# Hybrid decoder layer on 8 cores: in the last token tile the reciprocal comes ahead of the last weighing, and the third of four output pieces is finished by ScalarE and GpSimd

## The chip, the cores and the metric

The kernel runs on all 8 cores of one Trainium2 chip. The time is the device time in microseconds of the slowest core. The kernel before was timed in 3 runs, with a median of 616.18 us (615.91 to 617.25). Engines are called by the profile's names: PE (TensorE), DVE (VectorE), ACT (ScalarE), POOL (GpSimd) and SP (SyncE, which here only issues DMAs).

## The reference, cut to what matters

One layer takes a residual stream of 4 sequences of 2048 tokens by 2048 channels, and 16 meta tokens ahead of each sequence. Cut to its skeleton:

```
hn = rms_norm(h, pre_norm_w)
z  = hn @ w_in + b_in                        # 5 groups of 1024 columns
y_lru  = rg_lru(conv4(z_lru)) * silu(g_lru)  # gated linear recurrence over time
y_conf = conformer_conv(u_conf) * silu(g_conf)
y  = concat([y_lru, y_conf]) @ w_out
h  = h + rms_norm(y, post_norm_w)            # y * rsqrt(mean(y*y) + eps) * w
```

The change concerns the last line alone. For a row y of 2048 channels the output is `x + (y * w) * r`, where `r = 1 / sqrt(sum(y*y)/2048 + eps)` is one number per token. It is known only when all 2048 channels of the token have been computed and squared.

## The kernel before, in words

Every core owns 1024 tokens of one sequence and keeps its weights and activations in its own SBUF; nothing is exchanged between cores. The kernel is written by engine: each engine has one program, a fixed list of instructions in the order of the code, and waits on semaphores (`e.wait_ge`) that instructions of other engines raise when they end (`.then_inc`). There is no scheduler; an engine that waits holds up everything that is behind it in its list. The long first part (normalisation, input projection, convolutions, recurrence, conformer branch) is untouched by the change.

The last stage is the output projection. It has 8 token tiles of 128 tokens; tile i has four pieces (`dsl` 0 to 3) of 512 channels, each in a PSUM bank of its own. PE computes a piece in 16 matmuls (L612). Then, for each piece:

- ACT squares it out of PSUM and sums along the row (L845, then a read of the accumulator that raises `a_osq`);
- DVE weighs it: `outt = psum * npost` (the function `weigh`, L1205), which raises `v_on`.

When the four sums of a tile are there, DVE adds them (L1218) and forms `sum/2048 + eps` (L1220), ACT takes the root (L848), DVE the reciprocal (L1224, raising `v_rs2`), and DVE finishes the four pieces: `outt = outt * r + x` (the function `finish`, L1211, raising `v_res`), where `x` is the residual tile `xe`, loaded long before. The fourth weighing is written between L1220 and the reciprocal. SP waits for each `v_res` in turn (L1371) and issues a DMA of 256 KB from the finished piece to HBM (L1372); at the very end it waits for all of them (L1375, L1376). ACT has nothing after its last root. The last instruction of POOL is a weight load issued some 100 us before the end.

Of the kernel before, what the change touches and what calls it, by code (L numbers as in the profile page):

```python
# [9 lines left out]
ALU = mybir.AluOpType  # L10
AF = mybir.ActivationFunctionType
# [20 lines left out]
    "d_vd0 d_vd1 d_vp0 d_vp1 d_vp2 d_vp3 "  # L32
    "p_iota p_xcb "
    "v_set v_sd v_rs v_hb v_tr v_v v_vh v_vfix v_xp v_xfix v_xc v_i v_u v_hin v_hst v_scan v_yl v_c "
    "v_mu v_msq v_var v_sub v_cn v_pw v_tot v_sd2 v_rs2 v_res v_xlz "
    "a_lam a_sq a_sd a_tr a_ub a_ubh a_r a_i a_m2 a_a a_m a_g a_gc a_c2 a_ln a_rstd a_s "
    "a_osq a_sd2 "
    "t_tr t_ub t_ua t_ubh t_uah t_xp t_xo t_g t_gc t_cv t_ga t_gx t_c31 t_sq t_pw t_op"
# [99 lines left out]
def build_program():  # L138
# [39 lines left out]
    with stack:  # L178
        S = Sems()
# [7 lines left out]
        def place(name, dims, dt, off=None):  # L187
            n = int(np.prod(dims)) * (2 if dt == BF16 else 4)
            if off is None:
                off = at[0]  # L190
                at[0] = off + (n + 31) // 32 * 32
            assert off % 4 == 0 and off + n <= SB_BYTES, (name, off, n)
            t = nc.alloc_sbuf_tensor_at(name, [128] + list(dims), dt, offset=base + off)
            return t.ap()
# [73 lines left out]
        XE = [place("xe%d" % i, (D,), F32, hnt0 + i * 16384) for i in range(2)]  # L268
        OUTT = [place("outt%d" % i, (D,), F32, hnt0 + 8192 + i * 16384) for i in range(2)]
# [18 lines left out]
        ORS = [vcol("osq", 7 * i + 6) for i in range(8)]  # L288
# [7 lines left out]
        d_xe = [S.d_xe0, S.d_xe1]  # L296
# [339 lines left out]
        def _(e):  # L636
# [201 lines left out]
            for i in range(8):  # L838
                for dsl in range(4):
                    e.wait_ge(S.t_op, 4 * i + dsl + 1)  # L840
                    if i == 0 and dsl == 0:
                        e.wait_ge(S.v_yl, 8)
                    else:
                        e.wait_ge(S.a_osq, 4 * i + dsl)
                    e.activation(out=JK2, in_=PSB[(i % 2) * 4 + dsl], func=AF.Square,  # L845
                                 accum_out=OSQ[i][:, dsl:dsl + 1]).then_inc(S.a_osq, 1)
                e.wait_ge(S.v_sd2, i + 1)
                e.activation(out=OSD[i], in_=OSD[i], func=AF.Sqrt).then_inc(S.a_sd2, 1)  # L848


        @block.vector
        def _(e):
# [111 lines left out]
            for j in (3, 4):  # L964
                i = 13 + 2 * (j - 3)
# [231 lines left out]
            def weigh(i, dsl):  # L1197

                sl = slice(512 * dsl, 512 * dsl + 512)
                e.wait_ge(S.a_osq, 4 * i + dsl + 1)  # L1200
                if i == 0 and dsl == 0:
                    e.wait_ge(S.d_npost, 16)
                if i >= 2 and dsl == 0:
                    e.wait_ge(d_out[i % 2], 64 * (i // 2))
                e.tensor_tensor(out=OUTT[i % 2][:, sl], in0=PSB[(i % 2) * 4 + dsl], in1=NPOST[:, sl],  # L1205
                                op=ALU.mult).then_inc(S.v_on, 1)

            def finish(i, dsl):
                sl = slice(512 * dsl, 512 * dsl + 512)
                e.wait_ge(S.v_on, 4 * i + dsl + 1)  # L1210
                e.scalar_tensor_tensor(out=OUTT[i % 2][:, sl], in0=OUTT[i % 2][:, sl], scalar=ORS[i],  # L1211
                                       in1=XE[i % 2][:, sl], op0=ALU.mult, op1=ALU.add).then_inc(S.v_res, 1)

            for i in range(8):
                for dsl in range(3):
                    weigh(i, dsl)
                e.wait_ge(S.a_osq, 4 * i + 4)
                e.tensor_reduce(out=OTOT[i], in_=OSQ[i], axis=AX.X, op=ALU.add).then_inc(S.v_tot, 1)  # L1218
                e.wait_ge(S.v_tot, i + 1)
                e.tensor_scalar(out=OSD[i], in0=OTOT[i], scalar1=1.0 / D, scalar2=EPS, op0=ALU.mult,  # L1220
                                op1=ALU.add).then_inc(S.v_sd2, 1)
                weigh(i, 3)
                e.wait_ge(S.a_sd2, i + 1)
                e.reciprocal(out=ORS[i], in_=OSD[i]).then_inc(S.v_rs2, 1)  # L1224
                e.wait_ge(S.v_rs2, i + 1)
                e.wait_ge(d_xe[i % 2], 16 * (i // 2 + 1))
                for dsl in range(4):
                    finish(i, dsl)


        @block.gpsimd
        def _(e):
            def load_win(q):
                if q >= 10:
                    sem, v = win_free(S, win_prev(q))
                    e.wait_ge(sem, v)
                e.dma_start(out=WIN[win_slot(q)], in_=win_d[WIN_COL[q]]).then_inc(d_win[win_slot(q)], 16)  # L1237

            def load_wout(cc):
                e.dma_start(out=WOUT[cc], in_=wout_d[cc * 128:(cc + 1) * 128, :]).then_inc(d_wout[cc // 4], 16)  # L1240

            def cast_xc(own, j, t):
                t0, n = (OT if own else PT)[t]
                e.wait_ge(S.v_xc, chain_n(own, j, t))
                e.tensor_copy(out=(XCBO if own else XCBP)[:, t0:t0 + n],  # L1245
                              in_=(XO if own else XP)[:, t0:t0 + n]).then_inc(S.p_xcb, 1)

            def taps(g4):
                if g4 >= 2:
                    e.wait_ge(S.t_c31, g4 - 1)  # L1250
                e.dma_start(out=DG[g4 % 2], in_=taps_d[g4].rearrange("p (a b) -> p a b", b=16)).then_inc(d_dg[g4 % 2], 16)

            e.iota(iota_i, pattern=[[1, 128]], base=0, channel_multiplier=-1).then_inc(S.p_iota, 1)
            e.iota(iota_b, pattern=[[16, 8], [0, 16]], base=0, channel_multiplier=-1).then_inc(S.p_iota, 1)
            e.wait_ge(S.d_vecs, 16)
            load_win(0)
            e.wait_ge(S.d_x0, 16)
            load_win(1)
            for q in range(2, NWIN):
                e.wait_ge(d_win[q - 2], 16)  # L1260
                load_win(q)
            e.wait_ge(S.d_x0, 48)
            for q in range(NWIN, 10):
                load_win(q)
            e.dma_start(out=wga, in_=wga_d).then_inc(S.d_wga, 16)
            e.dma_start(out=wgx, in_=wgx_d).then_inc(S.d_wgx, 16)
            e.dma_start(out=dg4, in_=dg4_d).then_inc(S.d_dg4, 16)
            for q in range(10, 22):
                if q in (10, 12, 14):
                    e.wait_ge(d_x[(q - 10) // 2], 64)  # L1270
                if q == 19:
                    e.wait_ge(S.v_hb, 17)
                    e.wait_ge(S.a_sq, 17)
                    taps(0)
                    taps(1)
                load_win(q)
            for j in range(8):
                if j > 0:
                    cast_xc(True, j - 1, 0)
                    cast_xc(True, j - 1, 1)  # L1280
                if j < 7:
                    taps(2 * j + 2)
                load_win(23 + 2 * j)
                cast_xc(False, j, 0)
                cast_xc(False, j, 1)
                cast_xc(False, j, 2)
                load_win(22 + 2 * j)
                if j < 7:
                    taps(2 * j + 3)
            e.wait_ge(S.t_xp, 24)  # L1290
            for ci in range(8):
                e.dma_start(out=PW[ci], in_=pw_d[ci * 128:(ci + 1) * 128, :]).then_inc(S.d_pw, 16)

            cast_xc(True, 7, 0)
            cast_xc(True, 7, 1)
            load_win(38)
            load_win(39)
            e.wait_ge(S.t_sq, 1)
            load_wout(0)
            load_wout(1)  # L1300
            e.wait_ge(S.t_cv, 40)
            load_wout(2)
            load_wout(3)
            e.wait_ge(S.t_gx, 40)
            load_wout(4)
            e.wait_ge(S.t_gc, 6)
            load_wout(5)
            for m in range(4):
                e.wait_ge(S.t_gc, 2 * (3 + m) + 2)
                load_wout(6 + m)  # L1310
                if m < 3:
                    e.wait_ge(S.t_t1, 2 * m + 2)
                    load_wout(10 + 2 * m)
                    load_wout(11 + 2 * m)


        @block.sync
        def _(e):
# [49 lines left out]
            for i in range(8):  # L1368
                for dsl in range(4):
                    sl = slice(512 * dsl, 512 * dsl + 512)  # L1370
                    e.wait_ge(S.v_res, 4 * i + dsl + 1)  # L1371
                    e.dma_start(out=out_q[i, :, sl], in_=OUTT[i % 2][:, sl]).then_inc(d_out[i % 2], 16)  # L1372
                if i < 6:
                    e.dma_start(out=XE[i % 2], in_=xo_q[i + 2]).then_inc(d_xe[i % 2], 16)
# [91 lines left out]
```

## Time and profile before

| | |
|---|---|
| median of 3 runs | 616.18 us (615.91 to 617.25) |
| span of the profiled execution (core 0, its slowest) | 615.3 us |
| spans of its 8 cores | 609.6 to 615.3 us |
| PE busy | 575.8 us, 94% of the span |
| DVE busy | 340.3 us, 55% |
| ACT busy | 295.5 us, 48% |
| POOL busy | 85.8 us, 14% |

The span runs from the first to the last instruction of the slowest core. It is the profiled execution's own time that the profile gives; the median of the runs is 0.9 us above it. The last matmul of the slowest core ends some 8 us before the span does, and everything that the change touches lies in these 8 us, between the last squares and the last DMA. A timeline row gives the start and the length of an instruction, or, with "x4", from the start of the first to the end of the last of four like ones.

### The profile page before, as it was taken

The page shows a single profiled execution, that of the slowest core. Times are in us where ns is not written, and L with a number is a line of the kernel's source. Part 1 is how long each engine was busy: PE and PEld are TensorE (multiplying, and loading weights), DVE is VectorE, ACT ScalarE, POOL GpSimd, SP SyncE. Part 2 cuts the span into 40 slices and gives each one's busy share as a digit, 9 for nine tenths or more (in the row PEclk, how much of TensorE's full clock was granted, in tenths as well). Part 3 has the DMA queues.
Part 4 walks back from the last instruction along what each step waited for, and adds up shares of the span by engine and source line. Part 5 has one row for each costly group of instructions (what it writes and reads, how often), then busy time and mean ns, then how long its engine had stood idle before and what let it go on. Part 6 is the DMA issues. An engine that isn't in the chain of part 4 may idle for free.

```text
span 615.3 us, 10932 instructions; the slowest of 8 cores (609.6 to 615.3 us)
## 1 busy us (share of the span) xinstructions
PE 575.8 (94%) x3815; PEld 317.3 (52%) x3872; DVE 340.3 (55%) x500; ACT 295.5 (48%) x450; POOL 85.8 (14%) x129
## 2 busy tenths in 40 slices
PE   4579899999999999999999999995999999999994
PEld 1567755555455555555565555542554444444442
DVE  4256455551124586878778686849327515344443
ACT  2349475651124757575766757337983004121211
POOL 1102001000102132231314131620210000000000
PEclk9999989999999999999999999997999999999998
DMA  8998999954899454444444452599997303444542
GB/s 182 235 225 232 229 225 236 229 108 88 150 182 157 79 105 79 78 77 79 77 78 81 80 97 55 82 163 167 163 157 161 135 1 126 148 138 136 159 160 93
DMA packets 30407, 83.57 MB, mean 136 GB/s; under 512 B 11249, under 2 KB 11377, under 8 KB 26993
## 3 DMA queue, kind: packets, MB, share of 16 engines
q0 software_dynamic: 11952, 43.52, 42.2%
q1 hardware_dynamic: 18402, 39.34, 21.1%
q8 instruction: 33, 0.54, 0.4%
q14 instruction: 20, 0.16, 0.1%
HBM read 115.82 MB, written 10.55 MB: 205 GB/s over the span
## 4 chain that ended last, share of the span: by engine, by line
PE 85%; DMA 7%; DVE 3%; issue 3%; ACT 2%; DVEq 0%; SPq 0%; ACTq 0%
PE ps L339 50%; PE ps L612 18%; DMA xs<-xo 7%; PE ps L603 4%; PE ps L467 4%; PE ps L494 3%; PE ps L330 2%; PE ps L477 1%; PE ps L481 1%; DVE c L1145 1%; PE ps L551 1%; PE ps L563 1%; ACT sprime L823 0%; DVE hnb L889 0%; DVE ip L1042 0%
## 5 line engine op out<-in xcount | busy, mean ns | idle before, releaser
L339 PE MATMUL ps<-hnt,win 128*128 128x512 bf16 (+3 forms) x1455 | 263.5, 335 | 16.7 <-ACT yc L805 6.6
L339 PEld LDWEIGHTS ps<-hnt,win 128*128 128x128 bf16 x1488 | 128.7, 99 | 130.6 <-issue 21.9
L845 ACT ACTIVATE jk<-ps 128x512 bf16<-128x512 f32 x32 | 19.1, 596 | 109.1 <-PE ps L612 108.8
L339 PE MATMUL ps<-hntp,win 128*128 128x346 bf16 (+2 forms) x576 | 66.0, 266 | 1.5 <-issue 1.3
L612 PE MATMUL ps<-wout,yl 128*128 128x512 bf16 x251 | 59.6, 379 | 0.3
L612 PE MATMUL ps<-wout,yc 128*128 128x512 bf16 x250 | 59.5, 379 | 0.3
L339 PEld LDWEIGHTS ps<-hntp,win 128*128 128x128 bf16 x576 | 42.8, 97 | 22.3 <-issue 1.7
L1205 DVE TENSOR_TENSOR outt<-ps,npost 128x512 f32<-128x512 f32 x32 | 22.0, 689 | 45.5 <-ACT jk L845 45.1
L1237 POOL DMA_DIRECT2D win<-w_in_r x36 | 19.2, 535 | 191.6 <-PE ps L339 114.3
L642 ACT ACTIVATE jk<-xs 128x2048 bf16<-128x2048 f32 (+1 forms) x17 | 32.4, 1906 | 20.8 <-DMA xs<-xo 18.7
L889 DVE SCALAR_TENSOR_TENSOR hnb<-xs,vecs,npre 128x2048 bf16<-128x2048 f32 (+1 forms) x17 | 39.9, 2350 | 1.8
L612 PEld LDWEIGHTS ps<-wout,yl 128*128 128x128 bf16 x256 | 25.1, 98 | 30.2
L612 PEld LDWEIGHTS ps<-wout,yc 128*128 128x128 bf16 x256 | 25.0, 98 | 30.3
L1245 POOL CAST xcbp<-xmp 128x346 bf16<-128x346 f32 (+1 forms) x24 | 30.9, 1289 | 24.3 <-DVE xmp L1022 24.1
L902 DVE SCALAR_TENSOR_TENSOR v<-ps,vecs,sg 128x512 bf16<-128x512 f32 x16 | 11.9, 748 | 37.5 <-PE ps L339 35.7
L467 PE MATMUL ps<-xl,dg__59 128*128 128x346 bf16 (+2 forms) x153 | 30.4, 336 | 0.4
L776 ACT ACTIVATE csq<-c 128x512 f32<-128x512 f32 x16 | 10.1, 630 | 38.7 <-DVE c L1088 38.7
L741 ACT ACTIVATE rp<-ps,vecs 128x346 f32<-128x346 f32 (+1 forms) x24 | 13.2, 549 | 30.5 <-DVE vecs L1051 16.6
L603 PE MATMUL ps<-st,pw 128*128 128x512 bf16 x126 | 27.7, 379 | 0.1
L339 PE MATMUL ps<-hnt,wine 128*128 128x512 bf16 x124 | 27.4, 379 | 0.2
L330 PE MATMUL ps<-ident,hnb 128*128 128x128 bf16 (+1 forms) x272 | 19.1, 227 | 8.1 <-DVE hnb L889 7.6
L657 ACT ACTIVATE sg<-ps,vecs 128x512 f32<-128x512 f32 x16 | 10.9, 687 | 32.8 <-PE ps L339 28.8
(129 smaller groups left out, 710.4 us busy)
## 6 DMA issues: line engine op xcount, KB each, us to landing
win<-w_in_r POOLq DMA_DIRECT2D x36, 512.0 KB, 8.6
dg<-taps POOLq DMA_DIRECT2D x16, 640.0 KB, 8.0
xs<-xo SPq DMA_DIRECT2D x8, 1024.0 KB, 12.6
xs<-xp SPq DMA_DIRECT2D x8, 1024.0 KB, 16.1
wout<-w_out POOLq DMA_DIRECT2D x16, 512.0 KB, 11.6
xe<-xo SPq DMA_DIRECT2D x8, 1024.0 KB, 5.7
out<-outt SPq DMA_DIRECT2D x32, 256.0 KB, 2.4
vd<-v SPq DMA_DIRECT2D x8, 264.0 KB, 9.5
```

Of the source, the lines that this page charges most:

```text
L330: ins = e.transpose(out=PST[TB + k // 8][:, k % 8, 0:n], in_=HNB[i % 3][0:n, k * 128:(k + 1) * 128], identity=ident[0:n, 0:n])
L339: ins = e.matmul(out, lhsT=WIN[win_slot(q)][:, k, :], rhs=rhs(k), start=(k == 0), stop=(k == KT - 1))
L467: ins = e.matmul(b[:, 0:n], lhsT=dg4[:, j * 4 + k, :], rhs=XL[j % 2][:, o + k:o + k + n], start=(k == 0), stop=(k == 3))
L494: ins = e.matmul(PSB[5][:, 128 * i:128 * i + 128], lhsT=DG[g4 % 2][:, 40 * i + 8 * m:40 * i + 8 * m + 8, :].rearrange("p a b -> p (a b)"), ...
L603: ins = e.matmul(PSB[PW_BANK[m % 8]], lhsT=PW[ci][:, co * 128:(co + 1) * 128], rhs=ST[:, ci, 4 * hh:4 * hh + 4, :].rearrange("p a b -> p ( ...
L612: return e.matmul(PSB[(i % 2) * 4 + dsl], lhsT=y[:, cc % 8, i * 128:(i + 1) * 128], rhs=WOUT[cc][:, dsl * 512:(dsl + 1) * 512], start=(cc ...
L642: e.activation(out=JK[0:n, :], in_=XS[i % 4][0:n, :], func=AF.Square, accum_out=SQ[i]).then_inc(S.a_sq, 1)
L845: e.activation(out=JK2, in_=PSB[(i % 2) * 4 + dsl], func=AF.Square, accum_out=OSQ[i][:, dsl:dsl + 1]).then_inc(S.a_osq, 1)
L889: e.scalar_tensor_tensor(out=HNB[i % 3][0:n, :], in0=XS[i % 4][0:n, :], scalar=RS[i], in1=NPRE[0:n, :], op0=ALU.mult, op1=ALU.mult).then_i ...
L1205: e.tensor_tensor(out=OUTT[i % 2][:, sl], in0=PSB[(i % 2) * 4 + dsl], in1=NPOST[:, sl], op=ALU.mult).then_inc(S.v_on, 1)
L1237: e.dma_start(out=WIN[win_slot(q)], in_=win_d[WIN_COL[q]]).then_inc(d_win[win_slot(q)], 16)
L1245: e.tensor_copy(out=(XCBO if own else XCBP)[:, t0:t0 + n], in_=(XO if own else XP)[:, t0:t0 + n]).then_inc(S.p_xcb, 1)
```

## The change

In tile 7 alone four things are different.

- DVE takes the reciprocal before the fourth weighing instead of after it, finishes pieces 0 and 1, then weighs piece 3, then finishes piece 3. It no longer finishes piece 2.
- ACT gets one instruction at the end of its list: a copy with a scale, `outt * r`, on piece 2 (128x512 float32, in place), which waits for the reciprocal and for the weighing of piece 2.
- POOL gets one instruction at the end of its list: `outt + xe` on piece 2 (128x512 float32, in place), which waits for that copy.
- SP issues piece 2 when POOL is done, and piece 3 when DVE has finished its 31st piece.

```
 ACT, at the end of its list
+            e.wait_ge(S.v_rs2, 8)
+            e.wait_ge(S.v_on, 31)
+            e.activation(out=OUTT[1][:, 1024:1536], in_=OUTT[1][:, 1024:1536], func=AF.Copy,
+                         scale=ORS[7]).then_inc(S.a_fin, 1)
 DVE
-                weigh(i, 3)
+                if i < 7:
+                    weigh(i, 3)
                 e.wait_ge(S.a_sd2, i + 1)
                 e.reciprocal(out=ORS[i], in_=OSD[i]).then_inc(S.v_rs2, 1)
                 e.wait_ge(S.v_rs2, i + 1)
                 e.wait_ge(d_xe[i % 2], 16 * (i // 2 + 1))
-                for dsl in range(4):
-                    finish(i, dsl)
+                if i < 7:
+                    for dsl in range(4):
+                        finish(i, dsl)
+                else:
+                    finish(7, 0)
+                    finish(7, 1)
+                    weigh(7, 3)
+                    finish(7, 3)
 POOL, at the end of its list
+            e.wait_ge(S.a_fin, 1)
+            e.wait_ge(d_xe[1], 64)
+            e.tensor_tensor(out=OUTT[1][:, 1024:1536], in0=OUTT[1][:, 1024:1536], in1=XE[1][:, 1024:1536],
+                            op=ALU.add).then_inc(S.p_res, 1)
 SP
-                    e.wait_ge(S.v_res, 4 * i + dsl + 1)
+                    if i == 7 and dsl == 2:
+                        e.wait_ge(S.p_res, 1)
+                    elif i == 7 and dsl == 3:
+                        e.wait_ge(S.v_res, 31)
+                    else:
+                        e.wait_ge(S.v_res, 4 * i + dsl + 1)
                     e.dma_start(out=out_q[i, :, sl], in_=OUTT[i % 2][:, sl]).then_inc(d_out[i % 2], 16)
```

DVE's list in the last tile, before (ps4 to ps7 hold the four pieces, vecs_43 the small per-token numbers, outt1_119 the output tile, xe1_117 the residual; brackets name the semaphores waited for):

```order
L1205 TENSOR_TENSOR outt1_119<-ps6,npost_120 128x512 [waits s_a_osq]
L1218 TENSOR_REDUCE vecs_43<-vecs_43 128x1 [waits s_a_osq]
L1220 TENSOR_SCALAR vecs_43<-vecs_43 128x1 [waits s_v_tot]
L1205 TENSOR_TENSOR outt1_119<-ps7,npost_120 128x512 [waits s_a_osq]
L1224 RECIPROCAL vecs_43<-vecs_43 128x1 [waits s_a_sd2]
L1211 SCALAR_TENSOR_TENSOR outt1_119<-outt1_119,vecs_43,xe1_117 128x512 [waits s_v_rs2,s_d_xe1,s_v_on]
L1211 SCALAR_TENSOR_TENSOR outt1_119<-outt1_119,vecs_43,xe1_117 128x512 [waits s_v_on] x3
```

The same place in DVE's list now:

```order
L1209 TENSOR_TENSOR outt1_119<-ps6,npost_120 128x512 [waits s_a_osq]
L1222 TENSOR_REDUCE vecs_43<-vecs_43 128x1 [waits s_a_osq]
L1224 TENSOR_SCALAR vecs_43<-vecs_43 128x1 [waits s_v_tot]
L1229 RECIPROCAL vecs_43<-vecs_43 128x1 [waits s_a_sd2]
L1215 SCALAR_TENSOR_TENSOR outt1_119<-outt1_119,vecs_43,xe1_117 128x512 [waits s_v_rs2,s_d_xe1,s_v_on]
L1215 SCALAR_TENSOR_TENSOR outt1_119<-outt1_119,vecs_43,xe1_117 128x512 [waits s_v_on]
L1209 TENSOR_TENSOR outt1_119<-ps7,npost_120 128x512 [waits s_a_osq]
L1215 SCALAR_TENSOR_TENSOR outt1_119<-outt1_119,vecs_43,xe1_117 128x512 [waits s_v_on]
```

The weighing of ps7 has moved behind the second finish, and one of the four finishes is gone. On SP, which issues the output DMAs, the end of the list before was:

```order
L1374 DMA xe0_116<-xo 128x2048
L1372 DMA out<-outt1_119 128x512 [waits s_v_res] x4
L1374 DMA xe1_117<-xo 128x2048
L1372 DMA out<-outt0_118 128x512 [waits s_v_res] x4
L1372 DMA out<-outt1_119 128x512 [waits s_v_res] x4
L178 UNCONDITIONAL_BRANCH [waits s_d_out0,s_d_out1]
```

And now:

```order
L1394 DMA xe1_117<-xo 128x2048
L1392 DMA out<-outt0_118 128x512 [waits s_v_res] x4
L1392 DMA out<-outt1_119 128x512 [waits s_v_res] x2
L1392 DMA out<-outt1_119 128x512 [waits s_p_res]
L1392 DMA out<-outt1_119 128x512 [waits s_v_res]
L178 UNCONDITIONAL_BRANCH [waits s_d_out0,s_d_out1]
```

The number of DMAs and their order are the same; the third of the last tile now waits for POOL, and the fourth stands behind it.

## Rows read from the trace of the kernel before

**Rows 1.** The spans by core: us from first to last instruction, granted clock.
```profile
core 0: 615.3 us, clock 0.988
```

**Rows 2.** The chain that ended last, at the end: start us, us, what.
```profile
608.59 0.40 issue
...
609.05 0.55 issue
```

**Rows 3.** The timeline of the end: start us, us, engine line op out<-in xcount.
```profile
607.97 0.19 ACT L845 ACTIVATION_READ_ACCUMULATOR jk<-ps 128x1 f32 x1
608.27 0.16 DVE L1218 TENSOR_REDUCE vecs<-vecs 128x1 f32<-128x4 f32 x1 [2.76 <-ACT jk L845]
608.53 0.15 DVE L1220 TENSOR_SCALAR vecs<-vecs 128x1 f32<-128x1 f32 x1
608.78 0.20 ACT L848 ACTIVATE vecs<-vecs 128x1 f32<-128x1 f32 x1 [0.61 <-DVE vecs L1220]
608.99 0.69 DVE L1205 TENSOR_TENSOR outt<-ps,npost 128x512 f32<-128x512 f32 x1 [0.30 <-issue]
609.60 0.15 DVE L1224 RECIPROCAL vecs<-vecs 128x1 f32<-128x1 f32 x1
609.99 2.74 DVE L1211 SCALAR_TENSOR_TENSOR outt<-outt,vecs,xe 128x512 f32<-128x512 f32 x4 [0.24 <-DVE vecs L1224]
610.81 2.32 SPq L1372 DMA_DIRECT2D out<-outt  x4
...
612.80 0.33 SPq L1372 DMA_DIRECT2D out<-outt  x1
```

**Rows 4.** Groups of DVE instructions by line: count, busy us, mean ns, idle before.
```profile
L1211 DVE SCALAR_TENSOR_TENSOR outt<-outt,vecs,xe 128x512 f32<-128x512 f32 x32 | 21.9, 746 | 1.9 <-DVE vecs L1224 1.9
```

**Rows 5.** Windows of 1 us: engines' busy us, clock, DMA share, GB/s.
```profile
612.00:613.00 1.00, 0.00 (x0) 0.00 (x0) 0.73 (x2) 0.00 (x0) 0.00 (x0) 0.50 1.01 371
613.00:614.00 1.00, 0.00 (x0) 0.00 (x0) 0.00 (x0) 0.00 (x0) 0.00 (x0) 0.50 1.02 383
614.00:615.00 1.00, 0.00 (x0) 0.00 (x0) 0.00 (x0) 0.00 (x0) 0.00 (x0) 0.50 0.41 158
```

**Rows 6.** Groups of ACT instructions by line, and a table load among them.
```profile
L776 ACT ACTIVATE csq<-c 128x512 f32<-128x512 f32 x16 | 10.1, 630 | 38.7 <-DVE c L1088 38.7
...
L848 ACT ACT_TABLE_LOAD x1 | 1.3, 1283 | 0.6 <-DVE vecs L1220 0.6
```

**Rows 7.** ACT's timeline at 59 us: a root, then a copy (L651).
```profile
59.25 0.19 ACT L646 ACTIVATE vecs<-vecs 128x1 f32<-128x1 f32 x1
60.24 0.38 ACT L651 ACTIVATE hntp<-ps 128x256 bf16<-128x256 bf16 x1 [0.80 <-PE ps L330]
```

**Rows 8.** POOL's casts (L1245): duration ns min/median/max, first and last start.
```profile
L1245 POOL CAST xcbp<-xmp x24: 473/1336/2407, 184.9 to 389.6; 128x346 bf16<-128x346 f32 x16, 128x348 bf16<-128x348 f32 x8
L1245 POOL CAST xcbo<-xmo x16: 613/614/938, 198.3 to 399.4; 128x512 bf16<-128x512 f32 x16
```

**Rows 9.** POOL's timeline at its first cast.
```profile
184.85 0.47 POOL L1245 CAST xcbp<-xmp 128x348 bf16<-128x348 f32 x1 [0.35 <-DVE xmp L1022]
```

**Rows 10.** The timeline at 389 us: a POOL cast that starts inside a DVE product.
```profile
389.42 1.22 DVE L1037 TENSOR_TENSOR io<-io,xmo 128x1024 f32<-128x1024 f32 x1
...
389.63 1.34 POOL L1245 CAST xcbp<-xmp 128x346 bf16<-128x346 f32 x1 [1.32 <-DVE xmp L1022]
```

**Rows 11.** The timeline at 398 us: two POOL casts and their DVE neighbours.
```profile
398.56 0.75 DVE L1022 TENSOR_SCALAR xmo<-ps,vecs 128x512 f32<-128x512 f32 x1
...
398.65 0.61 POOL L1245 CAST xcbo<-xmo 128x512 bf16<-128x512 f32 x1 [1.50 <-DVE xmo L1022]
...
399.23 0.68 DVE L1076 TENSOR_TENSOR sums<-sums,c 128x512 f32<-128x512 f32 x1
...
399.45 0.94 POOL L1245 CAST xcbo<-xmo 128x512 bf16<-128x512 f32 x1 [0.18 <-DVE xmo L1022]
...
399.83 1.10 DVE L1079 TENSOR_TENSOR sums<-sums,csq 128x512 f32<-128x512 f32 x1
```

**Rows 12.** DVE's sums (L1079): duration ns min/median/max over 15.
```profile
L1079 DVE TENSOR_TENSOR sums<-sums,csq x15: 682/691/1097, 206.3 to 399.8; 128x512 f32<-128x512 f32 x15
```

More of the change, by code:

```diff
@@ L34 @@
     "v_set v_sd v_rs v_hb v_tr v_v v_vh v_vfix v_xp v_xfix v_xc v_i v_u v_hin v_hst v_scan v_yl v_c "
-    "v_mu v_msq v_var v_sub v_cn v_pw v_tot v_sd2 v_rs2 v_res v_xlz "
+    "v_mu v_msq v_var v_sub v_cn v_pw v_tot v_sd2 v_rs2 v_res p_res a_fin v_xlz "
     "a_lam a_sq a_sd a_tr a_ub a_ubh a_r a_i a_m2 a_a a_m a_g a_gc a_c2 a_ln a_rstd a_s "
```

## The prediction

> **What bounds the kernel now.** I read the spans of the cores first, then the chain of waits, the timeline of the last 8 us, the windows of 1 us, and last the groups of ACT and POOL instructions. Core 0 is the slowest with 615.3 us [rows 1]. That span is the time I work against; the median of the runs, 616.18, lies 0.9 above it, and I carry a difference in the span over to the runs as it is. On the chain the reader sees that behind the last matmul nothing runs beside anything else for long: square, sum, root, weighing, reciprocal, four finishes, DMA. In the timeline [rows 3]: the accumulator read ends at 608.16, DVE's sum starts at 608.27, the root ends at 608.98, the fourth weighing starts at 608.99, the reciprocal at 609.60, the first finish at 609.99; the four finishes end at 612.73, and the last DMA is issued at 612.80. From there to the end of the span, at 615.3, are 2.5 us for its transfer and the last waits.
>
> Two pauses stand out. DVE is idle from 608.59 until the weighing at 608.99, put down to "issue" [rows 2], that is to nothing that the profile shows; and the reciprocal comes 0.61 us behind the weighing, though the root that it needs has been there since 608.98 [rows 3]. So the weighing stands on the path ahead of the reciprocal. After that come four finishes of 0.75 us [rows 4], one start every (2.74 - 0.75)/3 = 0.66 us [rows 3].
>
> In the windows the DMA share is 1.01 and 1.02 from 612 to 614, at 371 and 383 GB/s [rows 5]: a piece of 256 KB takes about 0.69 us, as long as a finish, so the four transfers follow each other without a gap. What counts is therefore both when the first piece goes out and when the last does.
>
> **The change, step by step, on core 0's clock.** From the end of an ACT instruction to the dependent start on DVE are 608.27 - 608.16 = 0.11 us; from a finish's end (609.99 + 0.75 = 610.74) to its DMA issue at 610.81 are 0.07 us [rows 3, 4]. A further wait in front of an instruction I take at 0.06 us, an estimate from the stretch between reciprocal and first finish, where three waits lie in 0.24 idle us [rows 3].
>
> 1. Reciprocal: root's end 608.98 + 0.11 = 609.09 instead of 609.60, 0.51 us earlier. The pause of 0.40 us goes with it, wherever it comes from: DVE waits for the root in that time anyway.
> 2. Finish 0 as before 0.39 us behind the reciprocal: 609.48. Finish 1: 610.15 to 610.90. Weighing: starts 610.81, takes 0.69, ends 611.50 [rows 3]. Finish 3 needs its result; from the sum's end to its dependent instruction are 608.53 - 608.43 = 0.10 us [rows 3], so it could start at 611.61 and, alone, end at 612.36. Before, the last one ended at 612.73. So DVE saves 0.37 us: 0.51 by the earlier start, nothing by the number of large instructions behind the reciprocal (four as before, a weighing for a finish), and 0.14 lost because the last finish waits for the weighing just ahead of it.
> 3. ACT: the reciprocal ends at 609.24; 0.11 for the hand-over and 0.06 for the second wait give 609.41. A 128x512 float32 instruction from SBUF to SBUF takes 0.63 us [rows 6], so 610.04. A function can need a table load of 1.28 us [rows 6]; at 59 us a copy follows a root with none in front of it [rows 7], so I count none.
> 4. POOL: from the end of a DVE instruction (398.56 + 0.75 = 399.31) to the start of the cast that waits for it are 0.14 us [rows 11]; with a second wait 610.04 + 0.14 + 0.07 = 610.25. How long a two-input add of 512 elements takes no row shows. Alone a cast takes 473 ns for 346 to 348 elements and 613 ns for 512 [rows 8]: 0.85 ns an element and 176 ns fixed. From below the price is 0.61 us (one input), from above 2.41 us (the longest POOL row, mostly waiting). I take an element read twice: 0.176 + 2 x 0.437 = 1.05 us, which is nearer to the row alone than to the row that waited. The first cast took 0.47 us [rows 9], so I add nothing for a first use.
>
> The Trainium skill (GPSIMD Engine Reference, 3.1 Elementwise) gives 4497 ns for such an add of 2048 elements on POOL; a quarter of it, 1.12 us, as an estimate, would move the sum below by 0.07 us.
>
> 5. POOL against DVE. The rows show the two holding each other up. A cast that starts at 389.63, inside a DVE product of two SBUF tiles that ends at 390.64, takes 1.34 us instead of 0.47 and ends 0.33 us behind the product [rows 8, 10]. The other way round, at 399.45 a cast takes 0.94 us, and DVE's next sum of two SBUF tiles, begun at 399.83, takes 1.10 us instead of 0.69 and ends 0.54 us behind the cast's end at 400.39 [rows 11, 12]. Beside an instruction that reads PSUM (398.56) a cast takes its usual 0.61 [rows 11]. So they take turns. The add asks at 610.25, inside finish 1, which reads two SBUF tiles; it gets its turn at 610.90 and ends at 610.90 + 1.05 - 0.14 = 611.81 (0.14 is the part of the 0.47 that the waiting cast had behind it). Finish 3 asks at 611.61, waits, and ends at 611.81 + 0.54 + 0.06 (it is 0.06 longer than the sum of rows 12) = 612.41, only 0.05 later than alone.
>
> The Trainium skill (SBUF — State Buffer, Who interferes with whom) says that a VectorE instruction with two SBUF inputs contends with a GpSimd instruction that reads SBUF, and one with at most one does not. The trace agrees at the three places above; the weighing, which has one SBUF and one PSUM input, would by this rule pass unhindered, and no row here shows it beside POOL.
>
> 6. SP: piece 2 at 611.81 + 0.07 = 611.88, piece 3 at 612.41 + 0.07 = 612.48; an issue takes 0.33 us [rows 3], so the first does not hold up the second. Before, piece 3 went at 612.80: 0.32 us earlier. Pieces 0 and 1 go 0.5 us earlier, the transfers of pieces 2 and 3 follow each other 0.60 us apart as about before, so the 2.5 us behind the last issue stay.
>
> Sum: 0.51 - 0.14 - 0.05 = 0.32 us. Span 615.3 - 0.3 = 615.0; runs 616.18 - 0.32 = 615.9 us. No edit touches PE, whose last matmul has ended by then.
>
> With the bounds of the add: at 0.61 us and no meeting with DVE the last finish ends at 612.36, and the gain is 0.37 (615.8). At 2.41 us it ends at 610.90 + 2.41 - 0.14 = 613.17, finish 3 at 613.77, the issue is at 613.84: 1.04 us later than before (617.2).
>
> **The rivals.**
> - POOL is last (slower). If DVE gets the port for finish 3 before POOL has had its turn, the add starts at 612.36 and ends at 613.27; piece 2 goes at 613.34, and piece 3, finished long before, stands behind it on SP until 613.34 + 0.33 + 0.07 = 613.74: +0.94, 617.1 us. It decides from the point where POOL ends later than 612.80 - 0.40 - 0.07 = 612.33. For it: POOL has one instruction against three of DVE in this stretch. Against it: in rows 10 and 11 POOL came in at the first change of instruction on DVE. 0.13.
> - The weighing is held up too, as one of its inputs is in SBUF: it ends at 611.81 + 0.54 = 612.35, finish 3 runs from 612.45 to 613.20, the issue is at 613.27: +0.47, 616.65 us. Nothing in the trace excludes it, but the PSUM reader of rows 11 passed. 0.10.
> - The copy on ACT needs a table: 610.04 becomes 611.32, the add runs from 611.53 to 612.58, finish 3 ends at 612.58 + 0.60 = 613.18, issue 613.25: +0.45, 616.6 us. Rows 7 speak against it. 0.03.
> - The change moves work but not the end, because the last 0.3 us go to the transfers, which are saturated already [rows 5]: 616.2 us. Against it: the first two start 0.5 us earlier. 0.07.
>
> **How the numbers follow.** The forecast, with both ways of the add inside 615.7 to 616.0, has the remaining 0.67. All cases lie between 0.4 us faster and 1.0 us slower. About 0.2%, or 1.23 us, is what a measurement of this kernel can tell from no change, so every case, even the worst, counts as the same; what remains is scatter (the three runs span 1.34 us) or something that I don't see, with the worst case nearest to the bound: 0.04 faster, 0.90 same, 0.06 slower. The range takes half of that scatter, 0.67, below the best case (615.8) and above the weighing's case (616.65): 615.1 to 617.3, which also holds the slower rival's 617.1.
>
> **What would show it.** In the changed profile the reciprocal should start 0.11 us behind the root's end, and finish 0 about 0.4 us later. ACT's copy should take about 0.63 us with no table load in front. POOL's add should start inside finish 1 and end about 0.9 us behind it; if it takes 1.05 us in all it met nobody, if its row is near 1.56 us the turns are as I said. The finish behind the weighing should end near the root's end + 3.4 us. The weighing should take 0.69 us; longer, and the second rival is there. SP's last wait should be for DVE; if it is for POOL, the first rival is. I am wrong as a whole if the span changes by more than 1.2 us: then something outside the last 8 us has moved.

## The result: 0.6% slower, and a drain that the sum had not counted

The changed kernel takes 620.11 us (median of 4 runs, 619.76 to 620.3). The kernel before, over 4 runs, takes 616.71 us (615.91 to 617.25). The ratio is 1.006, with a 95% interval of 1.0045 to 1.0075: 3.7 us slower by that ratio (2.8 to 4.6), 3.4 by the two medians. In the ratios here and below, executions more than 1.5% above the fastest of their kernel are left out. The forecast was 615.9 us, in a range of 615.1 to 617.3, and gave 0.06 to slower by over 0.2%.

The profiled execution has core 7 as its slowest, with a span of 618.2 us. Its timeline at the end, which answers to [rows 3] (start us, us, engine line op out<-in xcount; L848 is the last root, L1229 the reciprocal, L851 ACT's copy, L1215 a finish, L1209 a weighing, L1328 POOL's add):

```profile
607.54 0.20 ACT L848 ACTIVATE vecs<-vecs 128x1 f32<-128x1 f32 x1 [0.61 <-DVE vecs L1224]
608.20 0.16 DVE L1229 RECIPROCAL vecs<-vecs 128x1 f32<-128x1 f32 x1 [0.75 <-ACT vecs L848]
608.51 0.72 ACT L851 ACTIVATE outt<-outt,vecs 128x512 f32<-128x512 f32 x1 [0.77 <-DVE vecs L1229]
608.60 1.41 DVE L1215 SCALAR_TENSOR_TENSOR outt<-outt,vecs,xe 128x512 f32<-128x512 f32 x2 [0.24 <-DVE vecs L1229]
609.42 2.67 SPq L1392 DMA_DIRECT2D out<-outt  x4
609.44 1.69 POOL L1328 TENSOR_TENSOR outt<-outt,xe 128x512 f32<-128x512 f32 x1 [148.67 <-ACT outt L851]
609.93 0.68 DVE L1209 TENSOR_TENSOR outt<-ps,npost 128x512 f32<-128x512 f32 x1
610.72 0.96 DVE L1215 SCALAR_TENSOR_TENSOR outt<-outt,vecs,xe 128x512 f32<-128x512 f32 x1
```

All DMAs are issued by 612.1 and the last instruction of DVE ends at 611.7, yet the span runs until 618.2. What lies in between shows in the waits of SP (line waited for: us, times, longest):

```profile
SPq L178 <- PEq L178: 4.2, 1, 4.2
SPq L1396 <- DMA out<-outt: 1.8, 1, 1.8
SPq L1387 <- POOL outt L1328: 0.7, 1, 0.7
SPq L1389 <- DVE outt L1215: 0.2, 1, 0.2
```

SP waits 1.8 us for the last transfer, as before, and then another 4.2 us at L178, the barrier with which every engine's list closes; before, that wait was 0.2. The name behind the arrow is PE, but PE had long been there (its drain, in the next rows, ends at 606.2). Asked for all that happens on line L178, the trace names the one that was late (op xcount: duration ns min/median/max, first and last start us):

```profile
L178 PEldq DRAIN  x1: 4075/4075/4075, 602.1 to 602.1; - x1
L178 ACTq DRAIN  x1: 736/736/736, 608.5 to 608.5; - x1
L178 POOLq DRAIN  x1: 8591/8591/8591, 609.4 to 609.4; - x1
L178 DVEq DRAIN  x1: 978/978/978, 610.8 to 610.8; - x1
L178 SPq DRAIN  x1: 7/7/7, 614.0 to 614.0; - x1
```

Every engine drains before it reports to the barrier: a drain is an entry of its list that ends only when the engine's work ahead of it has ended (ACT's ends 0.04 us behind the copy, DVE's 0.05 us behind the last finish). PE's, ACT's, DVE's and SP's drains are done at 614.0 at the latest. POOL's starts with its add at 609.4 and takes 8.59 us, so it ends at 618.0, and the program with it. The same query on the kernel before, and SP's wait at the barrier there:

```profile
L178 POOLq DRAIN  x1: 12277/12277/12277, 461.5 to 461.5; - x1
L178 PEldq DRAIN  x1: 4075/4075/4075, 603.3 to 603.3; - x1
L178 ACTq DRAIN  x1: 214/214/214, 608.8 to 608.8; - x1
L178 DVEq DRAIN  x1: 2441/2441/2441, 610.3 to 610.3; - x1
...
SPq L178 <- PEq L178: 0.2, 1, 0.2
```

There POOL's drain was long as well, 12.28 us, but it began at 461.5, with the last weight load (154 us before the end of the span, not some 100 as I had put it), and had ended more than 140 us before anybody asked for it. The change gave POOL a last instruction in the last 10 us of the program, and so carried the drain to the end of the path. So not everything that the change touches lies between the last squares and the last DMA.

To compare kernels whose slowest core differs, all times with a sign below are counted from the start of the last root on the slowest core (608.78 in [rows 3], 607.54 above), from the traces; the end of the kernel before is given over its eight cores:

| kernel | reciprocal | POOL's late instruction: start, us | last DMA issue | POOL's closing drain: start, us | end of the span |
|---|---|---|---|---|---|
| before | 0.82 | none | 4.02 | -147, 12.28 | 6.4 to 6.5 |
| changed | 0.66 | 1.90, 1.69 | 4.22 | 1.88, 8.59 | 10.70 |

The end has moved by 4.2 to 4.3 us, which is within the interval of the ratio. The last DMA is issued 0.20 us later, not 0.32 us earlier as predicted. So two things are to be explained: the 4 us of the drain, and a forecast that missed by 0.5 us in the part that it did count.

### The profile page after: what moved, and what is told of

Its sections match the earlier page's. It is cut to its first block, busy times and chain, and to the rows that moved or that the text cites. A ratio compares the mean times of both kernels' runs of the same rounds, so it can differ in the third digit from the quotient of the medians.

```text
span 618.2 us, 10993 instructions; the slowest of 8 cores (613.0 to 618.2 us)
## 1 busy us (share of the span) xinstructions
PE 577.6 (93%) x3872; PEld 317.0 (51%) x3872; DVE 339.8 (55%) x499; ACT 297.0 (48%) x451; POOL 87.5 (14%) x130
## 3 DMA queue, kind: packets, MB, share of 16 engines
q0 software_dynamic: 11952, 43.52, 42.1%
## 4 chain that ended last, share of the span: by engine, by line
PE 87%; DMA 4%; DVE 4%; issue 2%; ACT 2%; DVEq 0%; SPq 0%; ACTq 0%; POOLq 0%
PE ps L339 52%; PE ps L612 18%; PE ps L603 4%; PE ps L467 4%; PE ps L494 3%; PE ps L330 2%; DMA win<-w_in_r 2%; DMA xs<-xo 1%; DVE hnb L893 1%; PE ps L477 1%; PE ps L481 1%; DVE c L1149 1%; PE ps L563 1%; PE ps L551 1%; ACT sprime L823 0%
## 5 line engine op out<-in xcount | busy, mean ns | idle before, releaser
L339 PE MATMUL ps<-hnt,win 128*128 128x512 bf16 (+2 forms) x1488 | 266.9, 335 | 15.9 <-ACT yc L805 6.6
L1209 DVE TENSOR_TENSOR outt<-ps,npost 128x512 f32<-128x512 f32 x32 | 22.0, 689 | 45.1 <-ACT jk L845 45.0
L467 PE MATMUL ps<-xl,dg__59 128*128 128x512 bf16 (+2 forms) x160 | 31.9, 338 | 0.0
L823 ACT ACTIVATE sprime<-c,vecs 128x128 bf16<-128x128 f32 x64 | 25.5, 482 | 0.0
```

Source lines behind the costliest of these rows:

```text
L339: ins = e.matmul(out, lhsT=WIN[win_slot(q)][:, k, :], rhs=rhs(k), start=(k == 0), stop=(k == KT - 1))
L467: ins = e.matmul(b[:, 0:n], lhsT=dg4[:, j * 4 + k, :], rhs=XL[j % 2][:, o + k:o + k + n], start=(k == 0), stop=(k == 3))
L823: e.activation(out=SP_[:, g, :], in_=C[:, g, :], func=AF.Silu, bias=vcol("lnbP", g), scale=vcol("lnwP", g)).then_inc(S.a_s, 1)
```

## The experiments

My theory was that POOL's closing drain sets the end, and that its length comes from what POOL did before the add. The rivals were that the loss lies in the hand-overs between DVE, ACT, POOL and SP, that a longer POOL list costs the time wherever it stands, and, for the drain's length, that it goes with the last instruction or is one fixed price.

**DVE instead of POOL adds piece 2.** POOL's add and its two waits are taken out; between DVE's weighing and its last finish stands:

```
                     weigh(7, 3)
+                    e.wait_ge(S.a_fin, 1)
+                    e.tensor_tensor(out=OUTT[1][:, 1024:1536], in0=OUTT[1][:, 1024:1536], in1=XE[1][:, 1024:1536],
+                                    op=ALU.add).then_inc(S.p_res, 1)
                     finish(7, 3)
```

> The changed kernel, but DVE and not POOL adds piece 2 (between the weighing and the last finish); ACT still scales it. Theory (the closing drain of POOL sets the end): POOL's list ends with its weight loads again, its drain lies at 460 us and is hidden, and the end follows the last DMA. Counted from the start of the last root, reciprocal +0.66, finishes +1.06 and +1.73, weighing +2.39, add +3.06, last finish +3.7 to +4.5, DMA issue +4.55, end about +6.9 instead of +6.4 before and +10.7 in the changed kernel: 617.2 us, 0.5 slower than before. Rival (the loss lies in the new order and the hand-overs between DVE, ACT and SP): it stays near 620.

There is no ratio for it: two of its four runs took 615.65 (the profiled one) and 615.22 us, the other two 660.7 and 723.6; the kernel before has a median of 614.85 us on the same chip. In its trace POOL's drain is back at 460 us and SP waits 0.2 us at the barrier:

```profile
SPq L1395 <- DMA out<-outt: 1.7, 1, 1.7
SPq L1386 <- DVE outt L1240: 0.8, 1, 0.8
SPq L1388 <- DVE outt L1215: 0.3, 1, 0.3
SPq L178 <- PEq L178: 0.2, 1, 0.2
```

The last issue comes at +4.41 and the end at +6.77, 0.3 us behind the kernel before. Without the POOL instruction the 4 us are gone; the new order, with the add as a fifth large instruction on DVE, stays a small loss in the trace.

**An unused add on POOL, late.** The kernel before, with this at the end of POOL's list:

```
+            e.wait_ge(S.v_rs2, 8)
+            e.tensor_tensor(out=RO[:, 0:512], in0=RO[:, 0:512], in1=RO[:, 512:1024], op=ALU.add).then_inc(S.p_res, 1)
```

> The kernel before, with one POOL add of 128x512 float32 on a tile that nobody reads, behind the last reciprocal; no engine waits for it. Theory: POOL's drain begins when this add has been issued, about 1.1 us behind the start of the last root, and takes 8.6 us, so the end comes at +9.9 instead of +6.4: about 620.1 us. Rival (the loss comes from DVE waiting for the port and from SP waiting for POOL): nothing waits here, only DVE's finishes are held up once, by at most 0.6 us: 616.7 to 617.3.

It is 1.0058 of the kernel before (1.0034 to 1.0082), although nobody waits for the add. Its timeline, its drain and SP's wait at the barrier:

```profile
607.30 0.15 DVE L1224 RECIPROCAL vecs<-vecs 128x1 f32<-128x1 f32 x1
607.61 1.26 POOL L1316 TENSOR_TENSOR ro<-ro 128x512 f32<-128x512 f32 x1 [147.88 <-DVE vecs L1224]
607.70 3.71 DVE L1211 SCALAR_TENSOR_TENSOR outt<-outt,vecs,xe 128x512 f32<-128x512 f32 x4 [0.24 <-DVE vecs L1224]
...
L178 POOLq DRAIN  x1: 8157/8157/8157, 607.6 to 607.6; - x1
...
SPq L178 <- PEq L178: 2.3, 1, 2.3
```

The drain ends at +9.25 and the span at +9.48, where the theory had +9.9 with an add stretched to 1.7 us. POOL started 0.09 us ahead of DVE's first finish here, so the add shows its own length, 1.26 us, and DVE pays: the four finishes take 3.71 us instead of 2.74, as the first one waits for the add to end. That puts the last DMA issue at +4.99, and still the end follows the drain.

**The same add, one tile earlier.** `e.wait_ge(S.v_rs2, 7)` in place of 8.

> As the kernel with the unused POOL add, but the add stands behind the reciprocal of the tile before, some 13.8 us earlier. Theory: the drain ends about 4 us before the last root and is hidden: 616.7 us, as before. Rival (POOL's longer list or a late POOL instruction as such costs the time, wherever the drain lies): about 620.

Measured: 0.9999 (0.9986 to 1.0013). The drain has the same length, but lies at 593.9 to 602.1:

```profile
L178 POOLq DRAIN  x1: 8161/8161/8161, 593.9 to 593.9; - x1
...
SPq L178 <- PEq L178: 0.2, 1, 0.2
```

The end is at +6.43. So it is neither the instruction nor the longer list but the place of the drain in time.

**A tiny last instruction.** As the unused late add, but `e.memset(RO[:, 0:1], 0.0)`.

> The kernel before, with one POOL fill of 128x1 (0.1 us) behind the last reciprocal, for which nobody waits. The late add of 128x512 had a closing drain of 8.16 us, 6.9 us beyond the add's end. Theory (a drain after DMAs costs 6.9 us behind whatever POOL did last): the drain is about 7.0 us, and the end lies about 8.3 us behind the start of the last root. Rival (its length goes with the size of the last instruction): under 1 us, end at +6.4.

```profile
608.07 0.10 POOL L1316 MEMSET ro<- 128x1 f32 x1 [147.85 <-DVE vecs L1224]
...
L178 POOLq DRAIN  x1: 6979/6979/6979, 608.1 to 608.1; - x1
...
SPq L178 <- PEq L178: 1.9, 1, 1.9
```

A fill of 0.10 us is followed by a drain of 6.98 us, and the span ends at +8.29, as the theory had it (one run, 616.85 us, where the kernel before has a median of 614.92 us on the same chip). Take the instruction's own length and the 0.01 to 0.03 us by which the drain's record starts ahead of it from the drain, and there remain 6.87 us behind the fill, 6.87 behind the unused add (8.16 - 1.26 - 0.03) and 6.87 behind the changed kernel's add (8.59 - 1.69 - 0.03). The rest does not depend on the last instruction.

**A drain of POOL's own, earlier.** The changed kernel with one line ahead of POOL's wait for ACT:

```
+            e.drain()
             e.wait_ge(S.a_fin, 1)
```

> The changed kernel, with a drain of POOL's own put behind its last weight load, 150 us before the end. Theory A (a drain of POOL has a length of its own behind a compute instruction): the closing one still takes 8.6 us, 620.1. Theory B (the drain pays for the DMAs that POOL has issued since the one before it; the drain at the program's start, with only small fills before it, takes 0.18 us): the early one takes about 12 us unseen, the closing one well under 2.5 us, the end follows the last DMA at +6.6: 616.9 us.

Measured: 0.9998 (0.9978 to 1.0019). The 4 us are gone with the add, ACT's copy and SP's waits all left in place. The early drain (L1326) and the closing one (L178):

```profile
L1326 POOLq DRAIN  x1: 11990/11990/11990, 459.5 to 459.5; - x1
...
L178 POOLq DRAIN  x1: 1794/1794/1794, 608.7 to 608.7; - x1
...
SPq L178 <- PEq L178: 0.2, 1, 0.2
```

The closing drain now ends 0.06 us behind the add (1.79 - 1.70 - 0.03). Of the two, theory B holds: the drain pays for what POOL has issued since the drain before it.

**The early drain ahead of the last 16 weight loads.** The same line put before `e.wait_ge(S.t_sq, 1)` and the loads of `w_out`.

> The changed kernel, with POOL's own drain put before its last 16 weight loads instead of behind them. Theory A (the closing drain pays per DMA issued since the drain before: 6.9 us for some 83, so 0.08 each): 16 x 0.08 = 1.3 us beyond the add's end, end at +5.1 behind the root by POOL, so set by the last DMA at +6.7. Theory B (one fixed price as soon as any DMA stands in between): 6.9 us beyond the add's end, end at +10.7.

```profile
L178 POOLq DRAIN  x1: 3112/3112/3112, 609.1 to 609.1; - x1
```

The closing drain takes 3.11 us, 1.38 beyond the add's end. POOL issues 83 DMAs in all (the page's list of DMA issues: 36 + 16 + 16 + 4 + 8 and three single ones). With 83, 16 and 0 of them since the last drain, it stays 6.87, 1.38 and 0.06 us beyond the last instruction: (6.87 - 0.06)/83 = 0.082 and (1.38 - 0.06)/16 = 0.083 us for each. The price grows with what has been issued; one fixed price would have given 6.87 here too. What is counted the runs do not tell apart: the last 16 loads are 19.3% of the DMAs, and also of the packets of POOL's queue (2304 of 11952) and of its bytes (8.4 of 43.5 MB). The end is set by the last DMA again, at +6.69 (one run, 615.44 us).

These figures hold for DMAs that had landed long before. A drain that starts with a load still under way is longer: the 12.28 us before and the 11.99 us of the early drain are more than 6.87 and the 0.53 us of the last issue. On all eight cores of the kernel before, that drain ends 3.7 us behind the last packet of POOL's queue; why that is less than 6.87 stays open.

**Where DVE's pause sits.** The pause of 0.40 us [rows 2], which I had counted as gone, is in the changed profile behind the root; its chain of waits reads (start us, us, what):

```profile
607.54 0.21 ACT vecs L848
607.75 0.03 issue
607.78 0.02 DVEq L1228
607.80 0.40 issue
608.20 0.17 DVE vecs L1229
```

The reciprocal starts 0.46 us behind the root's end instead of the 0.11 of a hand-over. Counted in the trace from 0, with the waits, the pause stands ahead of entry 1211 of DVE's list in both kernels, which was the last weighing and is now the reciprocal. So I moved the list by six entries that do nothing useful, in the kernel before:

```
+            for k in range(6):
+                e.memset(vecs[:, 460 + k:461 + k], 0.0)
             e.memset(vcol("eps"), EPS).then_inc(S.v_set, 1)
```

> The kernel before, with 6 fills of 128x1 added to DVE's list near its start. DVE's pause of 0.40 us stood at the 1211th recorded entry of its list in the kernel before (the last weighing) and at the same entry in the changed one (the reciprocal). Theory (the pause belongs to a place in the list): it moves 6 entries up, to the weighing of piece 2, where DVE has slack; the last weighing starts 0.3 us earlier, at -0.1 from the last root's start instead of +0.21, the reciprocal at +0.5, the end at +6.1 instead of +6.4. Rival (the pause belongs to the last tile's end, for instance to PE having stopped): nothing changes. The time itself, 0.3 us or 0.05%, will lie within what can be measured.

The end of its timeline (L1207 the weighings, L1226 the reciprocal):

```profile
601.76 0.69 DVE L1207 TENSOR_TENSOR outt<-ps,npost 128x512 f32<-128x512 f32 x1 [3.11 <-ACT jk L845]
604.86 0.16 DVE L1220 TENSOR_REDUCE vecs<-vecs 128x1 f32<-128x4 f32 x1 [2.41 <-ACT jk L845]
605.13 0.15 DVE L1222 TENSOR_SCALAR vecs<-vecs 128x1 f32<-128x1 f32 x1
605.23 0.69 DVE L1207 TENSOR_TENSOR outt<-ps,npost 128x512 f32<-128x512 f32 x1
605.84 0.15 DVE L1226 RECIPROCAL vecs<-vecs 128x1 f32<-128x1 f32 x1
```

The last weighing starts 0.10 us behind the start of the instruction ahead of it instead of 0.46 [rows 3], and the weighing of piece 2 has an idle time of 3.11 us ahead of it, where it is 2.76 in the trace of the kernel before. The pause has gone where DVE has slack. Counted in this trace, a pause of 0.40 to 0.42 us behind a wait that is already met, with DVE idle, stands ahead of the recorded entries 443, 955 and 1211 of DVE's list, which are 512 and 256 apart; ahead of entry 699, between them, the gap is 0.41 us too, but there DVE was still busy with the instruction before. The pauses at 443 and 1211 are there in the kernels before and after too, as 0.40 us. The reciprocal starts at +0.47, the last DMA issue comes at +3.67 instead of +4.02, and the end at +6.15. The time is 0.9983 of the kernel before (0.9964 to 1.0003): not told apart from it, as the 0.3 us would not be.

**Both: the early drain and the six entries, in the changed kernel.**

> The changed kernel with POOL's drain behind its last weight load and the 6 fills on DVE. Theory: the closing drain is hidden as in the run with two drains and the pause goes, so that the reciprocal starts at +0.3 behind the root's start instead of +0.66, the last DMA issue comes at +3.9 instead of +4.2 and the end at +6.3 instead of +6.7. Rival on the pause: end at +6.7. Either way within 0.1% of the kernel before.

The reciprocal starts at +0.30, the last issue comes at +3.87, the end at +6.32, all as the theory had them. The time is 0.9978 of the kernel before (0.9957 to 0.9999), where 0.1% at most had been expected. By the traces the last issue comes 0.15 us earlier than before, and the end lies at +6.3 to +6.5 over the eight cores, against +6.4 to +6.5; the rest of that ratio nothing in the last 8 us explains, and I leave it as scatter. Its reciprocal is 0.17 us earlier than that of the kernel with the six entries alone, but its last DMA is issued 0.20 us later. With both side costs taken out, the change has nothing to show against the old division of the work: the medians of the two on the same chip are 614.08 and 613.93 us.

## Why the prediction was wrong, step by step

- **The end behind the last DMA.** The sum took "2.5 us for its transfer and the last waits" behind the last issue, and looked at POOL only through SP's wait for piece 2. That POOL has to drain before the program can end had no term, and no rival had it: this is the step that failed. The end lies 6.48 us behind the last issue instead of 2.5, set by a drain that ends 6.87 us behind POOL's add. "All cases lie between 0.4 us faster and 1.0 us slower" was wrong for the same reason. The sign of being "wrong as a whole", a span that changes by more than 1.2 us, came up (2.9 us), but its reading failed: what moved lies behind the last matmul. The row was there to be read in the kernel before: a drain of 12.28 us, hidden. The term itself held: in the run with two drains the end is 2.47 us behind the last issue.
- **Step 1, the pause.** "The pause of 0.40 us goes with it, wherever it comes from: DVE waits for the root in that time anyway." It did not run beside the wait; it came behind it. The reciprocal was 0.16 us earlier and not 0.51. The run with six more entries shows that the pause belongs to a place in DVE's list; the places found are 256 and 512 entries apart. The Trainium skill (Runtime: NRT & Kernel Launch, Instruction fetch mechanics) says that an engine's instructions are fetched in blocks of 256, and that crossing a boundary is mostly hidden. The spacing agrees; the pause here is 0.40 us in the open. In the trace a packet of 8 KB on an instruction queue starts 0.67 us behind the start of entry 1211, before (609.66) and with the six entries (602.43); before, one also starts 0.66 us behind entry 1083, ahead of which DVE stood still for 0.24 us where the same step of the last tile took 0.04. That the pause is a fetch is argued from this, not shown.
- **Step 3, ACT.** The copy took 0.72 us, not 0.63, and had no table load: right in kind.
- **Step 4, POOL's price.** 1.05 us was too little. Alone, the add takes 1.26 us (the unused one). The quarter of the Trainium skill's figure (GPSIMD Engine Reference, 3.1 Elementwise), 1.12 us, was nearer than my estimate; the trace is 0.14 us above it.
- **Step 5, POOL and DVE taking turns.** Borne out, with the add's true price put in: finish 1 ends at +2.48, and 2.48 + 1.26 - 0.14 gives 3.60; the add ends at 1.90 + 1.69 = 3.59. The last finish ends 0.55 us behind the add (611.68 against 611.13), where 0.54 + 0.06 was forecast. The weighing passed in 0.68 us while the add ran, as the rule of the Trainium skill has it (SBUF — State Buffer, Who interferes with whom), which no row could show before.
- **Step 6, SP.** POOL's piece did not hold up the last one: SP waited last for DVE. The last issue came 0.52 us later than predicted (+4.22 against +3.70): 0.35 from the pause and 0.21 from the add, less 0.05 in the hand-over to the last finish. The copy's 0.09 cost nothing, since the add had to wait for finish 1 anyway.
- **The rivals.** POOL was not last on SP, the weighing was not held up, and no table was loaded. "The change moves work but not the end" came nearest in the time once the drain is out of the way (0.9998), but not by its mechanism: the last issue itself came 0.20 us later than before, and no gain was lost to the transfers.

## What to carry to other kernels

The end of a program is the latest of all engines' ends, and an engine that looks idle can have a closing cost that nothing shows until it stops being hidden: before giving such an engine work in the last microseconds, read its drain in the trace. Where POOL has issued many DMAs and is to help at the end, let it drain right behind the last of them, where nobody waits; here that took the loss away (0.9998) and gave no gain. And a pause that the profile puts down to nothing may belong to a place in an instruction list; it should not be booked as a gain until a run has moved it.

## What the runs showed of the hardware

- With the DMAs landed long before, POOL's drain took 0.06 us behind its last instruction with no DMA issued since the drain before, 1.38 with 16, and 6.87 with 83: 0.08 us for each DMA of some 0.5 MB, whatever the last instruction was (0.10, 1.26 or 1.69 us). Whether it goes by DMAs, packets or bytes is open.
- It is still paid 134 to 149 us behind the last of those DMAs. A drain that started with a load under way took 12.28 us and ended 3.7 us behind the queue's last packet (the kernel before).
- It is POOL's: SP's closing drain took 0.007 us in the same traces, although SP had issued 101 DMAs.
- DVE stood still for 0.40 us at places of its list that are 256 and 512 entries apart. Six entries put in front moved the pause to another instruction; a wait for another engine just ahead of the place did not hide it (the changed kernel's reciprocal).
- A finish of 0.75 us that met POOL's add took 0.97 us longer when the add had started 0.09 us ahead of it (the unused add), and 0.21 us longer when it came 0.41 us before the add's end.
